# L2 norm of the delta keys and queries moved from the token mixer into the input projection, with the projection's tiles in another order

### Which function is being tuned?

```python
def gated_deltanet(qkv, z, b_raw, a_raw, conv_w, a_log, dt_bias, norm_w):
    qkv_c = jax.nn.silu(causal_depthwise_conv(qkv, conv_w))
    q, k, v = split_cols(qkv_c, (DN_HEADS * DN_DK, DN_HEADS * DN_DK, DN_HEADS * DN_DV))
    q = l2norm(heads(q, DN_DK)) * DN_DK ** -0.5
    k = l2norm(heads(k, DN_DK))
    ...
    o = chunked_gated_delta(q, k, v, g, beta)

def reference(x, norm_w, w_in, ...):
    h = rms_norm(x, norm_w[l, 0])
    proj = h @ w_in[l]
    ...
    mix = jnp.concatenate([o_dn, o_cf, o_nsa], axis=-1) @ w_out[l]
    x = x + rms_norm(mix, norm_w[l, 1])
    ...
```

### Which lines change?

The squares, the sum over a head, the inverse root and the product move out of `DeltaForm` into the projection. There, each key or query tile goes through SiLU, `Square`, a matmul by `halves` for each piece of 512 tokens into one of two PSUM banks, `Ln`, `Exp` and one product, a few tiles after it was projected, and is stored normalised. The projection keeps 4 instead of 5 banks for its products, and its tiles stand in another order. `DeltaForm` transposes and multiplies what it loads, has three slots for it instead of two, and the places of its steps in the woven sequence are closer together (`SOLVE` is 7.5 instead of 11 form units plus 8).

```diff
 ROWS = [(t, LONG.get(t, AT_OWN)) for t in (
-    T_SM, T_DK, T_CF, T_CF + 1, T_DK + 1, T_CF + 2, T_CF + 3, T_DK + 2, T_DZ, T_DZ + 1, T_DV, T_DZ + 2, T_DV + 1, T_DQ,
-    T_DV + 2, T_DQ + 1, T_KC, T_DQ + 2, T_VC, T_NQ, T_KS, T_NQ + 1, T_VS, T_NQ + 2, T_KW, T_VW)]
+    T_SM, T_DK, T_CF, T_KS, T_DK + 1, T_CF + 1, T_VS, T_DK + 2, T_CF + 2, T_KC, T_DV, T_CF + 3, T_DQ, T_VC, T_DQ + 1, T_DV + 1,
+    T_DZ, T_DQ + 2, T_DV + 2, T_DZ + 1, T_DZ + 2, T_NQ, T_NQ + 1, T_NQ + 2, T_KW, T_VW)]
 assert sorted(t for t, _ in ROWS) == list(range(MT))
 EARLY = 2
+NORMED = [t for t, _ in ROWS if T_DQ <= t < T_DV]
...
-        RAW, SPLIT, ACC = 2, 3, 5
+        RAW, SPLIT, ACC = 2, 3, 4
         NR = len(ROWS)
-        XT, TURNED, FIRST = 5, 4, 4
+        XT, TURNED = 5, 4
...
+        root_row = {row_of[t] + (3 if t in LONG else 1): t for t in NORMED}
+        silu_row = {13: T_DV, 18: T_DV + 1, 24: T_DV + 2}
...
+        def conv_done(eng, tile):
+            if tile in NORMED:
+                eng.wait_ge(n_normed, NORMED.index(tile) + 1)
+            else:
+                eng.wait_ge(dn_step, conv_count(tile))
+        def conv_bufs(tile):
+            if tile in LONG:
+                return work[:, :], row[:, longs.index(tile) % 2, PAD:PAD + SEQ]
+            return own_work[:, conv_own.index(tile) % 2, :], own[:, shorts.index(tile) % 2, HIST:HIST + OWN]
+        def norm_pieces(tile):
+            first = sum(TB if t in LONG else 1 for t in NORMED[0:NORMED.index(tile)])
+            if tile in LONG:
+                return [(first + c, slice(c * NB, (c + 1) * NB), (spare, cf_bank)[c % 2][:, :]) for c in range(TB)]
+            return [(first, slice(0, OWN), spare[:, 0:OWN])]
...
                     if old in convolved:
-                        act.wait_ge(dn_step, conv_count(old))
+                        conv_done(act, old)
+                        if old in NORMED:
+                            store(old)
...
+            def store(tile):
+                buf, _ = conv_bufs(tile)
+                if tile in LONG:
+                    act.dma_start(proj[tile], buf).then_inc(conv_sent, 16)
+                else:
+                    act.dma_start(proj[tile][:, OWN_AT:], buf).then_inc(own_conv_sent[conv_own.index(tile) % 2], 16)
             def silu(tile):
-                n = convolved.index(tile)
+                buf, _ = conv_bufs(tile)
                 act.wait_ge(dn_step, conv_count(tile))
-                if tile in LONG:
-                    buf, to, sent = work[:, :], proj[tile], conv_sent
-                else:
-                    b = conv_own.index(tile) % 2
-                    buf, to, sent = own_work[:, b, :], proj[tile][:, OWN_AT:], own_conv_sent[b]
                 act.activation(buf, buf, ACT.Silu).then_inc(silu_done, 1)
-                act.wait_ge(silu_done, n + 1)
-                act.dma_start(to, buf).then_inc(sent, 16)
+                act.wait_ge(silu_done, 1 + silus.index(tile))
+            def root_sums(tile):
+                buf, sums = conv_bufs(tile)
+                m, pieces = NORMED.index(tile), norm_pieces(tile)
+                act.activation(sums, buf, ACT.Square).then_inc(n_squared, 1)
+                act.preload_act_table_set(LOG_EXP)
+                for n, at, bank in pieces:
+                    act.wait_ge(n_summed, n + 1)
+                    act.activation(sums[:, at], bank, ACT.Ln, bias=eps[:, :]).then_inc(n_logged, 1)
+                act.wait_ge(n_logged, pieces[-1][0] + 1)
+                act.activation(sums, sums, ACT.Exp, scale=-0.5).then_inc(n_rooted, 1)
...
-            between = {2: softplus, 7: decays, 11: cf_squares, 13: cf_root, 15: cf_out}
+            between = {2: softplus, 5: decays, 16: cf_squares, 18: cf_root, 19: cf_out}
+            silus = [rows[r] for r in range(NR) for rows in (silu_row, root_row) if r in rows]
...
-            waiting = []
             for r, (tile, pieces) in enumerate(ROWS):
                 if r in between:
                     between[r]()
+                if r in silu_row:
+                    silu(silu_row[r])
+                    store(silu_row[r])
+                if r in root_row:
+                    silu(root_row[r])
+                    root_sums(root_row[r])
+                if root_row.get(r - 1, T_DK) < T_DK:
+                    conv_done(act, root_row[r - 1])
+                    store(root_row[r - 1])
                 if pieces is AT_OWN:
                     take_short(r)
                 else:
                     take_long(r)
                 if r + SPLIT < NR:
                     split(r + SPLIT)
-                if waiting and r - row_of[waiting[0]] >= 1:
-                    silu(waiting.pop(0))
-                if tile in convolved:
-                    waiting.append(tile)
-            for tile in waiting:
-                silu(tile)
...
+            def normalise(tile):
+                buf, roots = conv_bufs(tile)
+                m = NORMED.index(tile)
+                dve.wait_ge(n_rooted, m + 1)
+                if tile in LONG:
+                    dve.tensor_tensor(buf, buf, roots, ALU.mult).then_inc(n_normed, 1)
+                else:
+                    dve.scalar_tensor_tensor(buf, buf, DH ** -0.5, roots, ALU.mult, ALU.mult).then_inc(n_normed, 1)
...
-            between = {1: small_by_token, 2: log_decay, 5: summed_decay, 8: decay_rows, 11: cf_center, 14: cf_scale}
+            between = {1: small_by_token, 2: log_decay, 4: summed_decay, 6: decay_rows, 15: cf_center, 18: cf_scale}
...
+                if r in root_row:
+                    normalise(root_row[r])
                 if tile in convolved:
                     convolve(tile)
...
             def cf_mean():
                 pe.wait_ge(cf_step, 2 * CF_TAPS)
+                pe.wait_ge(n_logged, 3 * TB)
...
+            def sum_squares(tile, some):
+                _, squares_of = conv_bufs(tile)
+                pe.wait_ge(n_squared, NORMED.index(tile) + 1)
+                for n, at, bank in norm_pieces(tile)[some]:
+                    if n >= 2:
+                        pe.wait_ge(n_logged, n - 1)
+                    if n >= TB * 3:
+                        pe.wait_ge(n_logged, n)
+                    pe.matmul(bank, halves[:, :], squares_of[:, at], start=True, stop=True).then_inc(n_summed, 1)
...
-            between = {2: turn_small, 5: sum_decays, 8: turn_decays, 11: cf_mean, 13: cf_variance}
+            between = {2: turn_small, 4: sum_decays, 5: turn_decays, 15: cf_mean, 17: cf_variance}
...
                 for c in range(len(ROWS[r][1])):
                     for k in range(KT):
                         product(r, c, k)
+                    tile = root_row.get(r)
+                    if tile in LONG and c < 2:
+                        sum_squares(tile, slice(2 * c, 2 * c + 2))
+                    elif tile in NORMED and tile not in LONG and c == 2:
+                        sum_squares(tile, slice(0, 1))
...
 class DeltaForm:
+    KV_SLOTS = 3
     def __init__(self, sc, shared, ring):
         self.sh = shared
         sb = sc.sb
-        self.kv = sb("kv", [P, 2, 6, P])
+        self.kv = sb("kv", [P, self.KV_SLOTS, 6, P])
         self.bc = sb("bc", [P, 2, 2, DN_HEADS, CHUNK])
-        self.sq = sb("sq", [P, 2, 3 * P])
-        self.kn = sb("kn", [P, 3, P])
-        self.kv_in, self.bc_in, self.stored = ([sc.sem(f"{n}{b}") for b in range(2)] for n in ("kv_in", "bc_in", "stored"))
+        self.kv_in = [sc.sem(f"kv_in{b}") for b in range(self.KV_SLOTS)]
+        self.bc_in, self.stored = ([sc.sem(f"{n}{b}") for b in range(2)] for n in ("bc_in", "stored"))
         self.q_in = [sc.sem(f"q_in{n}") for n in range(OWN_TILES)]
         lists = shared.lists
-        self.pe = Steps(sc.sem("pe"), lists("l2k kt vt kkA kkB", "l2q l2k kt vt kkA kkB qkA qkB"))
-        self.v = Steps(sc.sem("dve"), lists("kn off diff kb kd bv atA atB", "qn kn off diff kb kd bv atA atB qkA qkB"))
-        self.a = Steps(sc.sem("act"), lists("sq lnk rsk e", "sq lnq rsq lnk rsk e"))
+        self.pe = Steps(sc.sem("pe"), lists("kt vt kkA kkB", "kt vt kkA kkB qkA qkB"))
+        self.v = Steps(sc.sem("dve"), lists("off diff kb kd bv atA atB", "off diff kb kd bv atA atB qkA qkB"))
+        self.a = Steps(sc.sem("act"), lists("e", "e"))
         self.p = Steps(sc.sem("pool"), lists("eb", "em eb"))
-        v, a = self.v, self.a
-        self.bank = Banks(ring, {"l2q": (a, "lnq"), "l2k": (a, "lnk"), "kt": (v, "kd"), "vt": (v, "bv"), "kkA": (v, "atA"),
-                                           "kkB": (v, "atB"), "qkA": (v, "qkA"), "qkB": (v, "qkB")})
+        v = self.v
+        self.bank = Banks(ring, {"kt": (v, "kd"), "vt": (v, "bv"), "kkA": (v, "atA"), "kkB": (v, "atB"), "qkA": (v, "qkA"),
+                                 "qkB": (v, "qkB")})
...
         yield -12
-        if t >= 2:
-            sp.wait_ge(self.v.sem, self.v.after("kn", t - 2))
-            sp.wait_ge(self.pe.sem, self.pe.after("vt", t - 2))
```

(146 more changed lines are left out.)

### Where does the old version spend its time?

How to read it: one execution, slowest core, us unless ns; L and a number is a source line. 1 busy time by engine, 2 the same in 40 slices (tenths; PEclk the granted TensorE clock), 3 DMA queues, 4 the chain that set the end, 5 groups by cost and what they waited for, 6 DMA issues and landing times. The chain is left out here.

```text
span 1079.8 us, 16714 instructions; the slowest of 8 cores (1055.8 to 1079.8 us)
## 1 busy us (share of the span) xinstructions
PE 885.0 (82%) x6768; PEld 743.4 (69%) x6768; DVE 538.3 (50%) x1102; ACT 386.2 (36%) x629; POOL 226.5 (21%) x153
## 2 busy tenths in 40 slices
PE   2889999999998274656688877898894769999996
PEld 2678888888887173533556755666684559999996
DVE  4556986561000153695484289577333465344422
ACT  6556242432211112424325233434341363343322
POOL 5124121221111100301000112210001032333441
PEclk9999999999999577877878586898995779999998
DMA  7323232323221796346515521522200966455521
GB/s 254 97 65 104 72 103 85 101 83 122 89 77 73 173 163 135 58 67 96 102 53 68 117 67 30 97 39 31 67 9 24 325 219 214 175 197 193 197 60 39
DMA packets 104636, 117.16 MB, mean 108 GB/s; under 512 B 56560, under 2 KB 88176, under 8 KB 100080
## 3 DMA queue, kind: packets, MB, share of 16 engines
q1 hardware_dynamic: 101536, 103.64, 36.7%
q10 hardware_dynamic: 3024, 12.45, 3.0%
HBM read 95.14 MB, written 20.94 MB: 107 GB/s over the span
## 5 line engine op out<-in xcount | busy, mean ns | idle before, releaser
L72 PE MATMUL proj_acc<-layer_h_hi,proj_w_hi 128*128 128x512 f32 (+2 forms) x456 | 167.2, 367 | 0.0
L73 PE MATMUL proj_acc<-layer_h_lo,proj_w_hi 128*128 128x512 f32 (+2 forms) x456 | 166.1, 364 | 0.0
L74 PE MATMUL proj_acc<-layer_h_hi,proj_w_lo 128*128 128x512 f32 (+2 forms) x456 | 166.0, 364 | 0.0
L278 POOL TENSOR_TENSOR proj_w_lo<-proj_w_raw,proj_w_hi 128x1024 fp32r<-128x1024 f32 x25 | 64.8, 2592 | 203.6 <-ACT proj_w_hi L296 203.5
L72 PE MATMUL out_bank<-out_h_hi,out_gu_hi 128*128 128x256 f32 x352 | 100.4, 285 | 3.7 <-POOL out_gu_lo L2141 3.7
L73 PE MATMUL out_bank<-out_h_lo,out_gu_hi 128*128 128x256 f32 x352 | 100.4, 285 | 0.0
L74 PE MATMUL out_bank<-out_h_hi,out_gu_lo 128*128 128x256 f32 x352 | 100.3, 285 | 0.0
L2136 POOL TENSOR_TENSOR out_w_lo<-out_w_raw,out_w_hi 128x1024 fp32r<-128x1024 f32 x22 | 73.8, 3359 | 110.9 <-ACT out_w_hi L2212 110.9
L74 PEld LDWEIGHTS proj_acc<-layer_h_hi,proj_w_lo 128*128 128x128 f32 x456 | 85.6, 188 | 13.2
L72 PEld LDWEIGHTS proj_acc<-layer_h_hi,proj_w_hi 128*128 128x128 f32 x456 | 85.7, 188 | 13.0
L73 PEld LDWEIGHTS proj_acc<-layer_h_lo,proj_w_hi 128*128 128x128 f32 x456 | 85.7, 188 | 12.8
(11 more groups left out here) (293 smaller groups left out, 1798.9 us busy)
## 6 DMA issues: line engine op xcount, KB each, us to landing
out_gu_raw<-in_w_gate_up SPq DMA_DIRECT2D x22, 1024.0 KB, 6.9
proj_w_raw<-in_w_in SPq DMA_DIRECT2D x26, 512.0 KB, 3.7
out_w_raw<-in_w_down SPq DMA_DIRECT2D x22, 512.0 KB, 4.5
turn_xt<-in_x SPq DMA_DIRECT2D x16, 512.0 KB, 4.4
proj<-proj_work ACTq DMA_DIRECT2D x6, 1024.0 KB, 4.9
form_kv<-proj SPq DMA_DIRECT2D x16, 384.0 KB, 6.1
form_bc<-rows SPq DMA_DIRECT2D x32, 192.0 KB, 6.7
proj<-proj_row ACTq DMA_DIRECT2D x4, 1024.0 KB, 4.0
```

Source lines behind the costliest of these rows:

```text
L72: pe.matmul(out, w_hi, a_hi, start=start, stop=False)
L73: pe.matmul(out, w_hi, a_lo, start=False, stop=False)
L74: return pe.matmul(out, w_lo, a_hi, start=False, stop=stop)
L278: pool.tensor_tensor(w_lo[:, r % SPLIT, :], w_raw[:, r % RAW, :], w_hi[:, r % SPLIT, :].bitcast(F32), ALU.subtract).then_inc(lo_done, 1)
```

### What were the times without the change?

| | before |
|---|---|
| median of 3 runs | 1085.11 us |
| the runs | 1096.45, 1085.11, 1077.9 us |
| the profiled execution | 1081.9 us, span 1079.8 us on its slowest core |
| spans of the cores | 1055.8 to 1079.8 us |
| granted TensorE clock, mean of a core | 0.879 to 0.902 |
| TensorE matmul busy | 885.0 us (82%) |
| VectorE busy | 538.3 us (50%) |
| ScalarE busy | 386.2 us (36%) |
| GpSimd busy | 226.5 us (21%) |

### What was expected?

TensorE was taken to bound the projection, and its work and waits in a fixed sequence to count in the mixer; 20 us more minus 36 us less made about 16 us faster: 1069 us, between 1042 and 1089.

### Faster or slower?

Change in run time: +1.1%.

The changed kernel took 1094.83 us (median of 4 runs, 1092.31 to 1099.63) against 1087.44 us before on the same footing. The ratio is 1.0106, with a 95% interval of 1.006 to 1.0151: slower by about 1%, some 11 us. Ratios leave out executions in a slower state of the chip and compare with the kernel before on the same chip, so they need not be the quotient of two medians given here.

A forecast was written before the change was run, and what follows sets the result against it.

The forecast's parts named there:

- 20 us more in the projection: Projection: the added sums, about 17 to 19 us, plus some 3 us of TensorE waits, about 20 us more.
- 36 us less in the mixer: Mixer: 19 us of TensorE work and some 17 us of waits go away, 36 us in all.
- TensorE's waits for the norm in the projection: Projection: TensorE waits for ScalarE's SiLU and Square ahead of the sums, some 3 us.
- the removed work in the mixer: Mixer: the 18 sums of squares leave TensorE, and their 19.0 us count in full as gain.
- VectorE has room: Projection: the three VectorE products and ScalarE's work find room beside a saturated TensorE.
- The norm's price in the projection: Projection: added matmuls plus TensorE's waits for SiLU and Square, about 20 us more.
- The matmuls: Projection: 12 added matmuls of 512 columns and 3 of 256 cost about 17 to 19 us, scaled by columns.
- The waits of the norm's chain: Mixer: waits for squares (36.2 us) and normalised keys (21.3 us) vanish; some turn into others, some 17 us gained.
- the first loaded tile: Mixer: the longest vanished wait, 12.8 us, and likely another at the start, turn into waits for the loaded tile.
- The way to a slower kernel that the forecast named: Projection loses 35 us to held-back PSUM banks, mixer gives back only 20: 1100 us; slower by over 2% had chance 0.09.

### Why was the prediction wrong?

The forecast was 16 us faster (1069 us, 1042 to 1089): 20 us more in the projection, 36 us less in the mixer. Measured was a ratio of 1.0106, some 11 us slower, with the projection 35.6 us longer and the mixer 19.4 us shorter by the traces. Two steps failed, each worth about half of the 27 us between: TensorE's waits for the norm in the projection, put at 3 us, and the removed work in the mixer, counted in full at 19 us.

**The main cause of the loss: VectorE's queue in front of one small tile.** The new tile order puts the second Conformer convolution (30 dependent steps, 15.59 us on VectorE) ahead of the 2 us convolution of the first query tile. The norm makes ScalarE, and then TensorE's fixed sequence, wait for that tile: ScalarE 16.35 us, TensorE 11.67 us. After that TensorE runs at a granted clock of 0.50 up to 290 us, with 0.43 instead of 0.23 us from one projection matmul to the next, which costs some 2 us more. With the Conformer convolution moved behind the query tile, and TensorE's mean over its channels moved to match, the projection ended at 368.75 us instead of 382.7 us, and the kernel went from a ratio of 1.0106 to 0.9985 (0.9943 to 1.0026). These 14 us alone turn a change without a measurable difference into a loss. The forecast allowed 3 us for all waits of TensorE for the norm, and they came to 16.7 us, these 11.7 us and 5.0 us for the key tiles; it looked at each engine's total (VectorE has room) and not at what stands in its queue ahead of the tile that TensorE needs next.

**The norm's price in the projection without that queue, 20 us, was right by luck; its parts were not.** In two kernels with the new order and the Conformer convolution moved, the projection ended at 348.75 us without the norm and at 368.75 us with it: 20.0 us. The matmuls were put too high, at 17 to 19 us, scaled by columns from the 19.0 us for which the 18 sums of the mixer showed TensorE busy. That time was taken at the mixer's lower granted clock (0.79), and it holds the end of each record, which overlaps the next matmul. What a sum costs on a full TensorE is read from the starts of its neighbours in the timeline (change, core 1; line 685 is the sum, lines 72 to 74 the projection's products):

```profile
237.10 0.39 PE L74 MATMUL proj_acc<-layer_h_hi,proj_w_lo 128*128 128x512 f32 x1
...
237.33 1.02 PE L685 MATMUL proj_spare<-proj_row,proj_halves 128*128 128x512 f32 x2
...
238.19 1.02 PE L685 MATMUL proj_cf_bank<-proj_row,proj_halves 128*128 128x512 f32 x2
...
238.64 0.79 PE L72 MATMUL proj_acc<-layer_h_hi,proj_w_hi 128*128 128x512 f32 x1
...
239.27 0.39 PE L73 MATMUL proj_acc<-layer_h_lo,proj_w_hi 128*128 128x512 f32 x1
```

Between the starts of L74 and L73 lie 2.17 us. Without the sums it would be two steps of 0.22 to 0.23 us, so two sums cost 1.72 us, one 0.86 us; 12 of them and 3 of half the columns make 11.6 us. The 5.0 us of waits for the squares of the key tiles come on top; the last 3 to 4 us of the 20.0 are not split further.

**The 19 us of TensorE work in the mixer were counted in full and were worth little or nothing.** This is the step of the gain that failed. As a mean over the cores, TensorE's busy time in the mixer was 347.7 us before and 342.5 us in the change, 5.2 us less, although sums that had taken 19.0 us were gone. With 18 idle products of the same shape put back, 18.1 us of them, the kernel took the same time as the change (1.0106 both, known to about 9 us), and the mixer 463.0 us against 464.2 us; TensorE's busy time rose by 4.4 us. Two things show in the rows. The mixer is not bounded by TensorE's work alone, since TensorE is without a matmul for some 120 of its 464 us; and the granted clock of its first part was 0.75 with the idle products and 0.71 without them (medians of the cores), while the other matmuls took less time. The Trainium skill, "TensorE: Matmul & The Clock Gate" (Part 1), says that the clock is throttled by default and that activity releases it; the trace agrees in direction, with 0.71 and 0.75.

**The waits of the norm's chain, put at 17 us, are about what the mixer gave.** With the changed mixer behind the projection of before, and the norm left out, the kernel was 23 us faster (ratio 0.9784, 0.9717 to 0.985). In the change the mixer was 19.4 us shorter by medians and 21.9 us by means, of which 16.7 us are time in which TensorE had no matmul. Before, TensorE had waited 57.5 us for the squares and the normalised keys. Much of that seems to have come back as waits for other things: 11.2 us for the first loaded tile, as the forecast had it, 9.2 us for the keys to compress, 16.3 us for the values to transpose. The forecast let all but 17 us of these waits move on, and that came out near. No run kept the old places in the sequence or the two slots, so how much of the gain is the closer weaving and the third slot stays open.

**The way to a slower kernel that the forecast named came out in its sizes, but not in its mechanism.** It said that the longer chain through ScalarE and VectorE would hold back PSUM banks, of which one fewer is left, and cost 35 us in the projection, while the mixer, paced by its serial carry, gave back 20. The chain it blamed does run through VectorE, but in the change TensorE waited for the sum's input and not for a bank. Without the norm, with four banks and the query tile in its place, the projection ended at 348.75 us, 1.7 us later than before. The order alone, with the query tile still behind the Conformer convolution, cost 10.9 us in the projection and 0.9% in all (1.0087, 1.0049 to 1.0125); there TensorE did run out of banks, for 6.9 us, because of the same tile. That the carry paces the mixer no run tested.

The terms add up: 20.0 us for the norm, 13.9 us for the queue and 1.7 us for the order and the banks are the 35.6 us of the projection; less 19 to 23 us in the mixer, they make 13 to 17 us. Measured were 11.5 us, with an interval of 6.5 to 16.4.

### What carries over to other kernels?

When a step of a chain moves into a stage where one engine is full, the engines beside it having room says little: follow the first short tile through each engine's fixed sequence and ask what long piece of work stands ahead of it there. Work taken from an engine that waits a quarter of the time anyway need not be a gain by itself: here 18 us of it put back left the kernel's time as it was, to within some 9 us. Waits that vanish mostly turn into the next wait: here some 17 of 57.5 us were gained. The cost of a matmul on a full TensorE is read from the distance between starts, not from the length of a record.

### What did the runs show of the hardware?

VectorE's convolution steps with two SBUF operands (128x2048 elements) took 2.35 us or 4.37 us, and the long ones go with GpSimd's low-part products. In the two traces, before and after, all 136 steps that began while such a product ran took the longer time, and none of the other 152 did, even when a product began within the step. The new order has 12 long steps of 18 on every core, the order before 5. In the change (core 1), the three steps from 252.12 us on took 13.20 us together, while GpSimd did three such products; the three from 95.10 us on, with GpSimd free until 100.23 us, took 7.12 us:

```profile
251.79 2.56 POOL L300 TENSOR_TENSOR proj_w_lo<-proj_w_raw,proj_w_hi 128x1024 fp32r<-128x1024 f32 x1 [26.20 <-ACT proj_w_hi L318]
254.81 3.96 POOL L300 TENSOR_TENSOR proj_w_lo<-proj_w_raw,proj_w_hi 128x1024 fp32r<-128x1024 f32 x1 [0.45 <-ACT proj_w_hi L318]
259.40 3.77 POOL L300 TENSOR_TENSOR proj_w_lo<-proj_w_raw,proj_w_hi 128x1024 fp32r<-128x1024 f32 x1 [0.63 <-ACT proj_w_hi L318]
```

```profile
95.10 7.12 DVE L534 SCALAR_TENSOR_TENSOR proj_work<-proj_row,proj_taps_dn,proj_work 128x2048 f32<-128x2048 f32 x3
```

Each step that begins within a product costs VectorE about 2.0 us more, 6 us in all here. These steps stand ahead of the query tile for whose sum TensorE waits from 273 us on, so by the order of the queue the 6 us are part of that delay. The Trainium skill, "GPSIMD Engine Reference" (8. Key points), says that GpSimd shares its SBUF interfaces with VectorE and contends with instructions that have two SBUF inputs; the trace agrees, with 4.37 and 2.35 us. No run here took the products away, so how much of the kernel's time this makes stays open.
